# Summing the squares of the first tokens on TensorE block by block, with other places for the modulation sums

**Profiler page.** The page is one execution under the profiler, slowest core; times in us unless marked ns, Lnnn a source line. Parts: engine busy times, 40 slices in busy tenths (PEclk is TensorE's granted clock), DMA queues, the critical chain, the costliest instruction groups (busy, mean ns, idle before and its releaser), DMA issues.

```text
span 364.1 us, 6502 instructions; the slowest of 8 cores (362.8 to 364.1 us)
## 1 busy us (share of the span) xinstructions
PE 356.6 (98%) x2374; PEld 291.3 (80%) x2374; DVE 211.1 (58%) x498; ACT 178.6 (49%) x367; POOL 132.7 (36%) x128
## 2 busy tenths in 40 slices
PE   7899999999999999999999999999999999999996
PEld 7786677888888788888888888888787878878884
DVE  1465566586765735469758465433575775653552
ACT  3343235663455414434362776876566567663210
POOL 2100000334211211007149845677699777620000
PEclk9999999999999999999999999999999999999999
DMA  7999865156644271867766534555666645356332
GB/s 184 310 334 285 270 212 200 59 182 136 128 81 176 45 178 56 257 164 222 188 179 194 156 78 120 154 143 140 162 174 171 165 128 148 101 124 224 86 116 88
DMA packets 34679, 59.33 MB, mean 163 GB/s; under 512 B 12104, under 2 KB 16712, under 8 KB 33624
## 3 DMA queue, kind: packets, MB, share of 16 engines
q1 hardware_dynamic: 34648, 58.92, 57.5%
HBM read 54.84 MB, written 4.96 MB: 164 GB/s over the span
## 4 chain that ended last, share of the span: by engine, by line
PE 93%; DMA 4%; DVE 1%; SPq 1%; issue 0%; ACT 0%; DVEq 0%
PE banks L363 25%; PE banks L365 23%; PE banks L364 23%; PE banks L917 6%; PE banks L882 5%; DMA mod_blocks<-w_mod 4%; PE banks L896 4%; PE banks L721 2%; PE banks L680 2%; PE banks L668 1%; PE banks L669 1%; PE banks L863 1%; PE banks L699 1%; PE banks L734 1%; SPq L407 1%
## 5 line engine op out<-in xcount | busy, mean ns | idle before, releaser
L1269 DVE TENSOR_TENSOR w_a<-w_raw,w_a 128x512 fp32r<-128x512 f32 x46 | 34.0, 754 | 39.8 <-ACT w_a L1005 39.7
L1005 ACT ACTIVATE w_a<-w_raw 128x512 fp32r<-128x512 f32 x64 | 38.5, 627 | 34.9 <-DMA w_raw<-weights 20.8
L363 PE MATMUL banks<-act_hi,w_a 128*128 128x512 f32 x128 | 51.5, 402 | 0.0
L365 PE MATMUL banks<-act_hi,w_a 128*128 128x512 f32 x128 | 50.0, 390 | 0.0
L364 PE MATMUL banks<-act_lo,w_a 128*128 128x512 f32 x128 | 49.9, 390 | 0.0
L576 POOL TENSOR_TENSOR h_rstd<-h_meansq,minus_half 128x8 f32<-128x8 f32 x14 | 23.9, 1709 | 52.2 <-DVE h_meansq L1315 52.2
L631 POOL TENSOR_SCALAR scores<-scores,rden 128x616 f32<-128x616 f32 (+1 forms) x32 | 27.0, 846 | 33.1 <-DVE rden L1594 33.1
L1560 DVE CUSTOM_DVE_ANT_0 scores<-banks,bias 128x616 f32<-128x616 f32 (+1 forms) x32 | 27.2, 856 | 19.5 <-PE banks L882 19.5
L363 PE MATMUL banks<-w_a,act_hi 128*128 128x512 f32 x96 | 38.4, 400 | 0.0
L364 PE MATMUL banks<-w_a,act_hi 128*128 128x512 f32 x96 | 37.4, 390 | 0.0
L365 PE MATMUL banks<-w_a,act_lo 128*128 128x512 f32 x96 | 37.4, 390 | 0.0
(11 more groups left out here) (143 smaller groups left out, 756.9 us busy)
## 6 DMA issues: line engine op xcount, KB each, us to landing
w_raw<-weights SPq DMA_DIRECT2D x72, 256.0 KB, 4.9
mod_blocks<-w_mod SPq DMA_DIRECT2D x8, 1024.0 KB, 10.5
w_gate<-w_gate SPq DMA_DIRECT2D x8, 512.0 KB, 6.4
bias<-bias_table SPq DMA_DIRECT2D x16, 240.0 KB, 3.6
bias<-bias_table SPq DMA_DIRECT2D x16, 180.0 KB, 3.3
x_t<-x_rows SPq DMA_DIRECT2D x5, 512.0 KB, 5.8
x_cols<-x_columns SPq DMA_DIRECT2D x5, 512.0 KB, 6.8
x_T<-x_first SPq DMA_DIRECT2D x4, 512.0 KB, 7.8
```

The source lines that it names most:

```text
L363: nc.tensor.matmul(bank, left[0], right[0], start=first, stop=False)
L365: return nc.tensor.matmul(bank, left[1], right[0], start=False, stop=last)
L1005: nc.scalar.activation(w_slot(n)[:, 0, :], raw[n % RAW][:], ACT.Copy).then_inc(w_hi, 1)
L1269: nc.vector.tensor_tensor(w[:, 1, :], raw[n % RAW][:], w[:, 0, :].bitcast(F32), ALU.subtract).then_inc(w_split, 1)
```

**Starting point.**

- time, median of 3 (lowest to highest): 365.73 us (365.67 to 366.02)
- the profiled execution's own time: 365.89 us
- its span, slowest core (core 7): 364.1 us
- spans of the 8 cores: 362.8 to 364.1 us
- TensorE products busy: 356.6 us, 98% of the span
- VectorE, ScalarE, GpSimd busy: 211.1, 178.6, 132.7 us
- granted TensorE clock, all 40 slices: 9 tenths or more
- last block of `w_mod` that the first modulation sum waits for: in at 16.46 us
- one product record on the chain (128x512): usually, first after a modulation sum, first after a turn: 0.23, 0.43, 0.35 us
- TensorE waits in the whole span: 1.9, 0.9, 0.8 and 0.5 us

**Computes.**

```python
def rms_norm(x, g):
    return x * lax.rsqrt(jnp.mean(x * x, axis=-1, keepdims=True) + EPS) * g

mod = jax.nn.silu(cond) @ w_ada + b_ada          # 1024 -> 3 * 1024: shift, scale, gate
h = rms_norm(x, norm_g) * (1.0 + scale) + shift
z = h @ w_in                                     # among its columns: keys and values
```

**Change tried.**

`WARM_UP` (47 warming products in one run) becomes 12, 3, 7 and 3 ahead of the pairs of blocks, and 3 behind the sums; the run ahead of the first key product goes from 15 to 11. Blocks 0, 2, 4 and 6 are squared by ScalarE, 1, 3, 5 and 7 by VectorE, and TensorE adds each block to four accumulating sums (32 products instead of 4); VectorE's seven additions go. The modulations of blocks 2 and 3, a pair before, are summed and turned separately. `SUM_AT` places the sum for the block after j: before the product of that number among block j's seven, and the turn two products later; it could lie among the four key products only, and can now lie among the value products. VectorE's split of the first key weights moves from ahead of the scaling of block 0 to between the two steps that make the first `h`.

```diff
--- before.py
+++ after.py
@@ -81,7 +81,7 @@
 B_MOD, QUADS = 4, 4
 B_SUMS, B_FIRST = (0, 1, 2, 3), 3
 B_RSTD = 4
-WARM_UP, WARM_ON = 47, 15
+WARM_AT, WARM_BY, WARM_ON = (12, 3, 7, 3), 3, 11
 B_TURN = (1, 2, 3)
 FIRST_K, FIRST_V = (7, 5, 0, 1), (6, 2, 3)
 COL_BANKS, TOK_BANKS = (0, 1, 2, 3), (4, 5, 6, 7)
@@ -92,8 +92,8 @@
 
 
 HALF = KT // 2
-GROUPED = ((0,), (1,), (2, 3), (4, 5), (6, 7))
-SUM_AT = {0: 1, 1: 1, 3: 0, 5: 0}
+GROUPED = ((0,), (1,), (2,), (3,), (4, 5), (6, 7))
+SUM_AT = {0: 3, 1: 2, 2: 2, 3: 2, 5: 0}
 STEPS = [[(k, c) for c in range(4)] for k in range(HALF)] + [[(k, c) for k in range(HALF, KT)] for c in range(4)]
 QUERY_TURNS = {0: (0, 1), 1: (2,), 3: (3,)}
 GATE_LOADS = {NKV + KT + 4: 2, NKV + KT + 5: 3, NKV + 2 * KT: 4, NKV + 2 * KT + 1: 5, NPIECE: 6, NPIECE + 1: 7}
@@ -265,8 +265,8 @@
 
     x_squared, x_meaned, x_rooted = sem("x_squared"), sem("x_meaned"), sem("x_rooted")
     columns_in, rstd_spread = sem("x_columns_in"), sem("x_rstd_spread")
-    ones_ready, first_squared, first_added, first_summed, first_meaned, first_rooted = (
-        sem(n) for n in ("ones_ready", "first_squared", "first_added", "first_summed", "first_meaned", "first_rooted"))
+    ones_ready, first_squared, first_squared_d, first_summed, first_meaned, first_rooted = (
+        sem(n) for n in ("ones_ready", "first_squared", "first_squared_d", "first_summed", "first_meaned", "first_rooted"))
     first_spread, first_taken, x_scaled = sem("first_spread"), sem("first_taken"), sem("x_scaled")
     h_made, h_rounded, h_split = sem("h_made"), sem("h_rounded"), sem("h_split")
 
@@ -698,12 +698,15 @@
                 for _ in range(count):
                     nc.tensor.matmul(banks[:, FIRST_K[0], 0:P], ident[:], ident[:], start=True, stop=True)
 
-            warm(WARM_UP)
-            pe.wait_ge(first_added, KT - 1)
-            for t in range(FIRST):
-                last = nc.tensor.matmul(banks[:, B_SUMS[t], 0:2], squares_T[:, 0, t * P:(t + 1) * P], ones[:],
-                                        start=True, stop=True)
+            for j in range(KT):
+                if j % 2 == 0:
+                    warm(WARM_AT[j // 2])
+                pe.wait_ge(first_squared_d if j % 2 else first_squared, j // 2 + 1)
+                for t in range(FIRST):
+                    last = nc.tensor.matmul(banks[:, B_SUMS[t], 0:2], squares_T[:, j, t * P:(t + 1) * P], ones[:],
+                                            start=(j == 0), stop=(j == KT - 1))
             last.then_inc(first_summed, 1)
+            warm(WARM_BY)
 
             def sum_mods(i):
 
@@ -748,11 +751,11 @@
                 for weights, first_banks, done in ((w_a, FIRST_K, k_done), (w_b, FIRST_V, v_done)):
                     pe.wait_ge(w_split, 2 * j + 1 + int(weights is w_b))
                     for t, bank in enumerate(first_banks):
-                        if weights is w_a and j in SUM_AT:
-                            if t == SUM_AT[j]:
-                                sum_mods(group_of(j + 1))
-                            if t == SUM_AT[j] + 2:
-                                turn_mods(group_of(j + 1))
+                        place = t + (FIRST if weights is w_b else 0)
+                        if place == SUM_AT.get(j):
+                            sum_mods(group_of(j + 1))
+                        if place == SUM_AT.get(j, KT) + 2:
+                            turn_mods(group_of(j + 1))
                         last = tile_product(t, bank, weights, j)
                         if j == KT - 1:
                             last.then_inc(done, 1)
@@ -1091,10 +1094,10 @@
                 last.then_inc(turned_hi, 1)
 
 
-            for j in range(HALF):
+            for j in range(0, HALF, 2):
                 square_first(j)
             tanh_cond()
-            for j in range(HALF, KT):
+            for j in range(HALF, KT, 2):
                 square_first(j)
             take_mods(0)
             round_w(0)
@@ -1363,11 +1366,9 @@
                 nc.vector.tensor_scalar(a_col[:, :, j], scale, scale1[:, j:j + 1],
                                         cols[:, C_NORM + j:C_NORM + j + 1], ALU.add, ALU.mult).then_inc(cols_made, 1)
 
-            def add_squares(j):
-                if j > 1:
-                    dve.wait_ge(first_added, j - 1)
-                dve.wait_ge(first_squared, j + 1)
-                nc.vector.tensor_tensor(squares_T[:, 0], squares_T[:, 0], squares_T[:, j], ALU.add).then_inc(first_added, 1)
+            def square_first(j):
+                dve.wait_ge(x_first_in[j // 2], 16)
+                nc.vector.tensor_tensor(squares_T[:, j], x_T[:, j], x_T[:, j], ALU.mult).then_inc(first_squared_d, 1)
 
             def scale_x(j):
 
@@ -1384,14 +1385,16 @@
                 dve.wait_ge(cols_made, j + 1)
                 nc.vector.tensor_scalar(hf[j % 2][:], x_T[:, j], a_col[:, 0, j:j + 1], b_col[:, 0, j:j + 1],
                                         ALU.mult, ALU.add).then_inc(h_made, 1)
+                if j == 0:
+                    split_w(0)
                 dve.wait_ge(h_made, j + 1)
                 dve.wait_ge(h_rounded, j + 1)
                 nc.vector.tensor_tensor(act_lo[:, j, 0:FIRST * P], hf[j % 2][:], act_hi[:, j, 0:FIRST * P].bitcast(F32),
                                         ALU.subtract).then_inc(h_split, 1)
 
 
-            for j in range(1, HALF):
-                add_squares(j)
+            for j in range(1, HALF, 2):
+                square_first(j)
             dve.wait_ge(cond_tanhed, 1)
             dve.wait_ge(cond_cleared, 1)
             halves = lambda ap: ap.rearrange("p (c k) -> p c k", c=2)
@@ -1408,21 +1411,21 @@
             nc.vector.tensor_scalar(gq[:], cols[:, C_GQ:C_GQ + 1], -DH ** -0.5, None, ALU.mult
                                     ).then_inc(consts_ready, 1)
 
-            for j in range(HALF, KT):
-                add_squares(j)
+            for j in range(HALF + 1, KT, 2):
+                square_first(j)
             dve.wait_ge(first_summed, 1)
             nc.vector.tensor_scalar(x_meansq[:, 0:FIRST], banks[:, B_SUMS[0]:B_SUMS[-1] + 1, 0], 1.0 / D, EPS, ALU.mult, ALU.add
                                     ).then_inc(first_meaned, 1)
-            split_w(0)
             dve.wait_ge(consts_ready, 1)
             scale_x(0)
             for j in range(KT):
                 if j:
                     split_w(2 * j)
-                if j in (0, 1) or j % 2 == 0:
+                group = GROUPED[group_of(j)]
+                if j == group[0]:
                     make_cols(j)
                 make_first_h(j)
-                if j > 1 and j % 2 == 0:
+                if j < group[-1]:
                     make_cols(j + 1)
                 split_w(2 * j + 1)
                 if j + 1 < KT:
```

**Predicted.** The prediction took TensorE to bound the kernel, busy almost without a break from 22.3 us. Its terms, 0.1 + 0.7 + 0.35 + 0.1, gave about +1.2 us minus a little absorbed by later waits: 366.8 us, range 365.2 to 367.6.

**Outcome.** Change in run time: +3.2%.

| | before | after |
|---|---|---|
| time, median of 5 | 366.02 us (365.67 to 366.72) | 377.62 us (376.87 to 378.52) |
| ratio | | 1.0315, 95% interval 1.0301 to 1.033 |
| profiled execution's time; span of its slowest core | 365.89; 364.1 us | 376.96; 375.2 us |
| first key product, median of the 8 cores | 21.46 us | 30.25 us |
| from there to the end of the span, median | 342.13 us | 344.41 us |

The kernel became 3.15% slower, about 11.6 us. The last two rows, which are read from each core's timeline, split it in two: 8.8 us are lost before the first key product, and 2.3 us behind it. Both come from one profiled execution of each kernel, and these two lie 11.1 us apart.

What follows compares the result with a forecast made beforehand.

Steps and rivals of the forecast that it cites:

- The step that failed: Before the first key product: a sum pair is spaced like a warming pair, about 0.23 us, so sums end near 17.0.
- the longer row: Ahead of the first key product: 57 pairs instead of 51, sums 1.3 us later, first product only 0 to +0.1 us.
- The late turn of the next modulation: First block: the turn moves behind two more products, 1.4 us, with 0.73 spare, so TensorE waits about 0.7 us.
- The later blocks: The two blocks after the first: the place leaves h just in time, costing 0 to 0.1 us each.
- The extra work: Blocks 2 and 3 one by one: two sums of 1.00 for one of 1.85, more switches, estimated +0.35 us.

**Why the prediction was wrong.**

It forecast 366.8 us, with 365.2 to 367.6; 377.62 us was measured, against 366.02 before. "Slower" was right, the size was not: of the 11.6 us, the terms that the prediction had in its sum make up 3.1, and the largest cause was not among them.

**The main cause: TensorE's clock, whose loss the prediction put at nothing without a reason.** The 32 sums of the change move only 2 columns each. The change puts them among 25 warming products where 47 had stood. On six of the eight cores in the profiled execution TensorE then ran at a granted clock of 0.50, 1.2 GHz, from about 10 to about 27 us, though its busy share was 100%; on the other two it did so from about 15 to 22 us. In five executions on eight cores each, no core kept the full clock (0.973 to 0.991 in the mean over the span). With the same sums merely widened from 2 to 128 columns the clock stayed at 1.00 and the kernel took 369.08 us, 8.5 us less. With 24 of the old kernel's 47 warming products narrowed to 2 columns, and nothing else changed, the clock fell and the kernel took 373.23 us instead of 365.7. With the block sums as the only change (the places of the modulation sums, the pair of blocks 2 and 3 and the split put back) it took 375.44 us. So the narrow products bring the clock down, not the new order of the squares or the waits. The Trainium skill says of this clock, in "TensorE: Matmul & The Clock Gate", section "What's actually happening", that "the default state is throttled, and activity releases the throttle". By its pace the trace agrees (one product in float32 is two instructions in it): on the slowest core's chain after the change the first 24 warming instructions took 5.28 us, 0.22 each, the next six 0.78, 0.13 each, and six at a granted clock of 0.50 later took 1.49, 0.25 each. The granted clock in the profile reads 1.00 in those first microseconds, before the change too, so for the start only the pace speaks. The runs of this case show further that an engine that the profile has as busy the whole time can still lose the clock.

**The step that failed** was "a sum is two instructions, as a warming product is, at nearly the same spacing", and so one pair is worth the other. In time at the full clock that is true: 16 sum instructions took 1.84 us, and 16 of 128 columns 1.95; from the second group of sums to the fourth, with the warming products between, it took 5.8 us in either form where the clock was full. But a warming product is there for what it keeps the array doing, and there the two are not alike. The sums were forecast to end near 17.0 us and ended at 23.2; at the full clock, in the widened form, they ended at 17.6 on the slowest core. The first key product, forecast to come "0 to +0.1 us" later, came 8.8 us later in the median of the cores, and 0.85 us later with the widened sums. In those TensorE ran its row of 25 warming products and 32 sums, 57 where 51 had stood, almost without a break on every core, and the first key product followed 5.44 us behind the last sum. The row began at the slower pace for a time that differed from core to core: its first 24 instructions took 4.5 to 5.5 us.

The prediction let the longer row cost almost nothing because VectorE's scaling of the first block had stood behind its split of the first key weights, until 19.26 us, and would find its data near 19.3 now that the split comes later. In kind that is right: with the block sums in place and TensorE at the full clock, the first key product came 6.29 us behind the last sum with the split where it had been (on the one core that kept its clock), and 5.44 us with the split moved. In size it was not enough: with the widened sums the scaling began at 19.97 us on the slowest core.

**The late turn of the next modulation was seen rightly.** In the first block the change turns the next modulation into columns two products later. The prediction read 0.73 us to spare against 1.4 us of delay, hence a wait of 0.7; 0.7 us was measured.

**The later blocks were mis-sized.** For the two blocks after that, whose h leaves just in time, the prediction allowed 0 to 0.1 us each, and it had no term for the start of the block behind them. Where h comes with no time to spare, the first weight load of the block waits for it and no longer runs beside the product ahead (0.45 us of waiting for one of them), and the block starts with a record of 0.50 us instead of 0.23. Over four such starts, the one behind the wait of 0.7 us included, that is 1.1 us. With the places, the separate sums and the later split as the only changes the kernel took 368.13 us, and 344.35 us from the first key product where it had taken 342.13. With the modulation sums moved to earlier places, and all else of this kept, it took 366.22 us, and 342.50 us in that stretch.

**The extra work was sized rightly.** Summing and turning the modulations of blocks 2 and 3 one by one was forecast to cost 0.35 us, and 0.37 was measured.

**The sum.** 8.5 us for the clock, 0.85 for the longer row ahead of the first product, 1.9 for the late places and 0.37 for one more sum and turn make 11.6 us, and 11.6 were measured. That they agree so closely is in part luck: beside the widened sums the last three terms give 3.1 us and 3.4 were measured, as the kernel before took 365.68 us in that comparison and 366.02 in the one with the change. Had the clock stayed up, the time would still have been above the forecast range, as the 369.1 us with the widened sums show.

**What to carry to other kernels.**

Where products are there only to keep TensorE's clock up, count what they make the array do and not their number or the busy share: before real work replaces them, ask whether it is as wide as they are. Only 2 and 128 columns were tried here; how wide is wide enough stays open. Read the granted clock in the profile of the changed kernel first, because it was three quarters of the loss here. And an operand that arrives "just in time" at TensorE is already late: the old places left 0.7 us to spare and lost nothing, the new ones left none and lost 0.27 us at each of four block starts. An earlier operand helps only when the engine is free to take it: behind the old 15 warming products the first h was ready 0.6 us before its product and nothing was gained.

**What the runs showed of the hardware.**

- The clock fell to half with TensorE at 5.00 us busy of 5.00, while wide and narrow products alternated. In the profiled execution after the change it stayed down for about 17 us on six cores and for about 7 us on two, and on the slowest core, whose last narrow sum ended at 23.2 us, it was back at 1.00 by 28 us.
- It fell at different times on the cores of one execution: near 10 us on the six cores and near 15 us on the two, whose spans are 6 us shorter (369 against 375 us). One core of one execution, with the block sums alone, did not fall at all.
- At the full clock, 128 moving columns instead of 2 cost sixteen sum instructions only 0.1 us (1.95 against 1.84 us). Their weight loads took 1.87 us in either form, so it is likely that these set the pace. The warming products between came sooner in return, and the whole row was no longer than with narrow sums.
- At the start of the kernel the granted clock of the profile reads 1.00, before the change and after, while the first 24 warming instructions run at 0.22 us each on the slowest core after the change and the next at 0.13. The clock before the change was therefore at its full level by the profile's reading throughout, but by its pace only from 5 to 7 us on, which differs from core to core.
